# Gate's tanh in halves with an early table load, weight splits moved, and key factors computed head by head

**Trace summary.** One profiled execution on the slowest core, in us unless ns is written; L12 is line 12 of the kernel. 1 busy time (PEld: TensorE's weight loads), 2 busy tenths in 40 slices (PEclk: granted clock), 3 DMA queues, 4 the chain that ended last, 5 costly groups with the idle time before them and its releaser, 6 DMA issues.

```text
span 636.6 us, 8884 instructions; the slowest of 8 cores (630.7 to 636.6 us)
## 1 busy us (share of the span) xinstructions
PE 595.9 (94%) x3388; PEld 458.4 (72%) x3388; DVE 337.5 (53%) x634; ACT 303.4 (48%) x584; POOL 136.6 (21%) x154
## 2 busy tenths in 40 slices
PE   4899999999999897999999998989999999999985
PEld 3688999999999686788888887979973333444420
DVE  4562658877687837562645655448620243652211
ACT  5565475666677636453545645447720212423100
POOL 0380101000000182550821803123320111200000
PEclk9999999999899999999999999999999999999999
DMA  8986466776567236202112048997794999999996
GB/s 251 338 286 198 151 212 193 209 199 197 141 199 219 72 107 193 67 1 68 65 33 101 1 116 247 298 329 252 220 303 136 263 276 289 332 339 321 340 338 195
DMA packets 35786, 128.76 MB, mean 202 GB/s; under 512 B 4000, under 2 KB 4256, under 8 KB 35744
## 3 DMA queue, kind: packets, MB, share of 16 engines
q1 hardware_dynamic: 35744, 128.20, 65.0%
HBM read 127.65 MB, written 0.52 MB: 201 GB/s over the span
## 4 chain that ended last, share of the span: by engine, by line
PE 64%; issue 11%; DMA 8%; DVE 6%; ACT 5%; POOL 4%; SPq 1%; ACTq 0%; DVEq 0%; POOLq 0%
PE bank L1634 18%; PE bank L2005 10%; PE bank L1638 9%; PE bank L1990 5%; DMA raw_c<-in_wob 3%; DMA raw_a<-in_ckv 3%; PE bank L1994 3%; PE bank L1655 2%; PE bank L1657 2%; PE bank L1656 2%; DMA raw_a<-in_wo 2%; POOL rk L540 2%; PE bank L1903 2%; DVE low_a L1042 1%; ACT prob L842 1%
## 5 line engine op out<-in xcount | busy, mean ns | idle before, releaser
L1042 DVE TENSOR_TENSOR low_a<-raw_a,high_a 128x1024 fp32r<-128x1024 f32 x108 | 130.2, 1231 | 66.0 <-ACT high_a L651 65.7
L651 ACT ACTIVATE high_a<-raw_a 128x1024 fp32r<-128x1024 f32 x110 | 112.5, 1053 | 39.0 <-DMA raw_a<-in_wo 25.5
L1634 PE MATMUL bank<-xq,high_a 128*128 128x384 f32 x320 | 95.8, 366 | 0.0
L1634 PE MATMUL bank<-qn,high_a 128*128 128x384 f32 x256 | 74.9, 362 | 3.0 <-DVE x L1398 1.6
L1638 PE MATMUL bank<-xq,low_a 128*128 128x192 f32 x320 | 77.7, 253 | 0.0
L1638 PE MATMUL bank<-qn,low_a 128*128 128x192 f32 x256 | 62.1, 252 | 1.2 <-POOL qn L600 1.2
L1638 PEld LDWEIGHTS bank<-xq,low_a 128*128 128x128 f32 x320 | 61.3, 192 | 0.0
L1634 PEld LDWEIGHTS bank<-xq,high_a 128*128 128x128 f32 x320 | 60.5, 190 | 0.1
L1655 PE MATMUL bank<-high_a,c_hi 128*128 128x512 f32 x128 | 51.1, 400 | 4.1 <-DVE kr_l L1042 2.4
L1634 PEld LDWEIGHTS bank<-qn,high_a 128*128 128x128 f32 x256 | 47.4, 188 | 4.3 <-DVE x L1398 2.5
L1657 PE MATMUL bank<-high_a,c_lo 128*128 128x512 f32 x128 | 50.0, 390 | 0.0
(11 more groups left out here) (280 smaller groups left out, 1141.8 us busy)
## 6 DMA issues: line engine op xcount, KB each, us to landing
raw_a<-in_gate SPq DMA_DIRECT2D x32, 512.0 KB, 4.3
raw_a<-in_wo SPq DMA_DIRECT2D x32, 512.0 KB, 4.9
raw_b<-in_bin SPq DMA_DIRECT2D x30, 512.0 KB, 8.8
raw_c<-in_bin SPq DMA_DIRECT2D x30, 512.0 KB, 10.4
raw_c<-in_wob SPq DMA_DIRECT2D x18, 512.0 KB, 19.0
raw_b<-in_wob SPq DMA_DIRECT2D x14, 512.0 KB, 19.2
raw_a<-in_qup SPq DMA_DIRECT2D x12, 512.0 KB, 4.3
raw_a<-in_ckv SPq DMA_DIRECT2D x10, 512.0 KB, 15.5
```

The source lines that it names most:

```text
L651: return nc.scalar.activation(dst, src, ACT.Copy)
L1042: return nc.vector.tensor_tensor(dst, src, high.bitcast(F32), ALU.subtract)
L1634: return nc.tensor.matmul(dst[:, 0:2 * WIN].rearrange("p (a w) -> p a w", a=2), w_hi[:, cols], both, start=first, stop=last)
```

**Starting point.**

| what | value |
|---|---|
| three timed runs | 643.99, 660.12, 642.16 us |
| the profiled execution's own time | 638.63 us |
| its span on the slowest core | 636.6 us |
| TensorE matmuls busy | 595.9 us (94%) |
| VectorE, ScalarE, GpSimd busy | 53%, 48%, 21% |
| window 156 to 163 us | TensorE busy 4.88 of 7.00 us, granted clock 0.82; ScalarE busy 6.91 |
| window 163 to 206 us | TensorE busy 43.00 of 43.00 us, granted clock 0.99 |
| window 262 to 281 us (heads 2 to 5) | TensorE busy 17.77 of 19.00 us, GpSimd 16.93 |
| window 568 to 612 us | DMA engines busy 1.00, 331 GB/s |
| the gate's two tanh | 1.49 us each, from 157.4 and 213.8 us |
| the gate's last multiply (L1222) on VectorE | 1.76 us, from 215.3 us |
| GpSimd, second group: `rk` starts; `kr_s` of head 6 ends | 261.50 us; 274.16 us |

**Computes.**

```python
def mla_mixer(h, cos, sin, w_in, g_qa, w_q_up, g_kva, w_kv_up, g_qn, g_kn, w_o):
    B, S, _ = h.shape
    proj = h @ w_in
    c_q, c_kv, k_rope, gate = jnp.split(
        proj, [MLA_Q_LORA, MLA_Q_LORA + MLA_KV_LORA, MLA_Q_LORA + MLA_KV_LORA + MLA_ROPE], axis=-1)
    q = (rms_norm(c_q, g_qa) @ w_q_up).reshape(B, S, MLA_HEADS, MLA_QK)
    kv = (rms_norm(c_kv, g_kva) @ w_kv_up).reshape(B, S, MLA_HEADS, MLA_NOPE + MLA_V)
    k_nope, v = jnp.split(kv, [MLA_NOPE], axis=-1)
    ...
    q = rms_norm(q, g_qn)
    k = rms_norm(k, g_kn)
    ...
    o = dense_causal_attention(q, k, v).reshape(B, S, MLA_WIDTH)
    return (o * jax.nn.silu(gate)) @ w_o
```

**Change tried.** The first tanh of the gate is issued as two halves, after gate chunks 9 and 10, and a one-column tanh into `den`, a buffer not yet in use, stands right after the position tables so that the table is loaded there. The second tanh, also in halves, goes from before the first keys to behind key tiles 0 and 1, each half behind one weight split that also used to come before the keys; VectorE's part of the splits and its last gate multiply move with them. The splits of head 1 go to head 2, those of head 2 to head 5 and those of head 5 to head 6. The power for `rk` is taken for one head (128x4) before that head's scaling, where it was taken for four heads (128x16) at once.

```diff
@@ -28,7 +28,7 @@
 BAND = 128
 WIN = OWN + BAND
 Q_TILES = ((0, OWN, S - P), (OWN, P, S))
-UNITS_BY_HEAD = {1: 8, 2: 10, 5: 12, 9: 14, 10: 16, 13: 18, 14: 20}
+UNITS_BY_HEAD = {2: 8, 5: 10, 6: 12, 9: 14, 10: 16, 13: 18, 14: 20}
 EPS = 1e-6
 THETA = 500000.0
 NEG = -1e30
@@ -576,17 +576,15 @@
             factors(F_C, TT)
             factors(F_Q, 2)
 
-            def key_factors(g):
+            def key_factors(g, e):
                 pool.wait_ge(s_kmean, g + 1)
-                v = k_mean[:, :, :].rearrange("p t h -> p (t h)")
-                inverse_root(rk[:, g % 2, :, :].rearrange("p t h -> p (t h)"), v, TT * A_GRP).then_inc(s_rk, 1)
+                inverse_root(rk[:, g % 2, :, e], k_mean[:, :, e], TT).then_inc(s_rk, 1)
 
             def scaled_keys(h):
 
                 g = h // A_GRP
-                if h % A_GRP == 0:
-                    key_factors(g)
-                    pool.wait_ge(s_rk, g + 1)
+                key_factors(g, h % A_GRP)
+                pool.wait_ge(s_rk, h + 1)
                 if h >= 2:
                     pool.wait_ge(s_ktr, 2 * h - 2)
                 at = h % A_GRP * NOPE
@@ -731,11 +729,13 @@
                     copy(sin_t[:, q * TW:(q + 1) * TW], bank[4 + q][:, 0:TW])
                     copy(cos_t[:, q * TW:(q + 1) * TW], bank[4 + q][:, TW:2 * TW]).then_inc(s_tab, 1)
 
-            def gate_tanh(b):
+            def gate_tanh(b, half):
                 act.wait_ge(s_gm, b + 1)
                 if b:
                     act.wait_ge(s_gate, 1)
-                nc.scalar.activation(th[:, :, :], gate[:, 8 * b:8 * b + 8, :], ACT.Tanh, scale=0.5).then_inc(s_th, 1)
+                at = 8 * b + 4 * half
+                nc.scalar.activation(th[:, 4 * half:4 * half + 4, :], gate[:, at:at + 4, :], ACT.Tanh,
+                                     scale=0.5).then_inc(s_th, 1)
 
             def latents_high(j):
                 act.wait_ge(s_cn, j + 1)
@@ -778,6 +778,7 @@
                 if j == 3:
                     latent_query_squares(j)
                     tables_out()
+                    nc.scalar.activation(den[:, 0:1], gains[:, 0:1], ACT.Tanh)
                     square(kr_sq[0:ROPE, :], kr0[0:ROPE, :]).then_inc(s_krsq, 1)
 
             for j in range(KD):
@@ -789,8 +790,8 @@
                 if j == 3:
                     act.wait_ge(s_cqn, 1)
                     copy(cq[:, :, 0:WIN], cq_raw[:, :, :]).then_inc(s_cqh, 1)
-                if j == 9:
-                    gate_tanh(0)
+                if j in (9, 10):
+                    gate_tanh(0, j - 9)
                 for i in queries_after(j):
                     splits(end_qup(i))
                     second_half(queries_at[i])
@@ -803,7 +804,6 @@
                         head_pair_rotated(i // 3 - 1)
             queries_gained(Q_CHUNKS - 1)
             head_pair_rotated(PAIRS_A - 1)
-            gate_tanh(1)
 
             def keys(g):
 
@@ -813,6 +813,9 @@
                     if g or t:
                         act.wait_ge(s_kss, TT * g + t)
                     square(k_sq[:, :], key_bank(g, t)[:, :]).then_inc(s_kc, 1)
+                    if g == 0 and t < 2:
+                        splits(unit("kup", 0) + RING_A - 2 + t)
+                        gate_tanh(1, t)
 
             def keys_high(h):
                 act.wait_ge(s_ktr, 2 * h + 1)
@@ -827,7 +830,7 @@
                     tile_ready(act, "vup", s_v, g, t)
                     copy(v_tok[:, t, :], value_bank(g, t)[:, :]).then_inc(s_va, 1)
 
-            splits(unit("kup", 0) + RING_A - 1)
+            splits(unit("kup", 0) + RING_A - 3)
             act.wait_ge(s_cl, KL)
             act.wait_ge(s_ql, A_HEADS)
             keys(0)
@@ -1217,7 +1220,7 @@
 
             def gate_silu(b):
 
-                dve.wait_ge(s_th, b + 1)
+                dve.wait_ge(s_th, 2 * b + 2)
                 v = gate[:, 8 * b:8 * b + 8, :]
                 nc.vector.scalar_tensor_tensor(out=v, in0=th[:, :, :], scalar=1.0, in1=v, op0=ALU.add,
                                                op1=ALU.mult).then_inc(s_gate, 1)
@@ -1255,7 +1258,7 @@
                     rest(cq[:, :, WIN:2 * WIN], cq_raw[:, :, :], cq[:, :, 0:WIN]).then_inc(s_cql, 1)
                 if j == 8:
                     gate_scaled(0)
-                if j == 10:
+                if j == 11:
                     gate_silu(0)
                 for i in queries_after(j):
                     splits(end_qup(i))
@@ -1276,7 +1279,6 @@
             queries_low(Q_CHUNKS - 2)
             queries_low(Q_CHUNKS - 1)
             head_pair_low(PAIRS_A - 1)
-            gate_silu(1)
 
             def keys(g):
 
@@ -1286,6 +1288,10 @@
                     dve.wait_ge(s_kc, TT * g + t + 1)
                     nc.vector.tensor_reduce(k_ss[:, t, :], k_sq[:, :].rearrange("p (h d) -> p h d", d=NOPE), AX_X,
                                             ALU.add).then_inc(s_kss, 1)
+                    if g == 0 and t < 2:
+                        splits(unit("kup", 0) + RING_A - 2 + t)
+                    if g == 0 and t == 2:
+                        gate_silu(1)
                 dve.wait_ge(s_kss, TT * g + TT)
                 nc.vector.scalar_tensor_tensor(out=k_mean[:, :, :], in0=k_ss[:, :, :], scalar=1.0 / QK,
                                                in1=kr_mean[:, :].unsqueeze(2).to_broadcast([P, TT, A_GRP]),
```

**Predicted.** TensorE was taken as busy 94% of the span, so only its idle stretches could be won back. The terms -3.1 - 2.0 + 1.0 + 0.2, about -4 us, from 643 us gave 639.2 us, range 635.5 to 644.5.

**After the run.** The changed kernel took 639.32 us (median of 5, 638.28 to 655.41) against 643.22 us for the kernel before on the same chip. The forecast was 639.2 us.

A forecast was written before the change was run, and what follows sets the result against it.

The forecast's parts named there:

- First tanh: At the gate, TensorE's 2.12 us wait for `q_g` and about 1.2 us of slowed clock nearly all go: 3.1 us less.
- First keys: Before key tile 2, the 1.73 us wait for `k_sq` and some short waits go: 2.0 us less.
- Head 3: At its key factor, where TensorE already waits 1.03 us, the extra GpSimd power costs 1.0 us more.
- Later groups: Key factors of three groups: the earlier first factor returns as a wait at head 6; nothing won, 0.2 us lost.
- Moved head splits: Weight splits moved to later heads fall beside full key tiles and are worth nothing.
- what follows only shifts along: The DMA-paced part after the heads has its loads released by the heads, so it shifts along; no size of its own.

**Why the prediction was right.**

The time was 3.7 us lower where about 4 were forecast, 639.3 us for 639.2. The main cause is that three idle stretches of TensorE were taken out: 2.12 us behind the gate's first tanh, 1.73 us in front of the third key tile, and 2.38 us in front of the second key group's second tile. The powers by head and the early table load took a part of it back, 1.1 us of the third stretch among it, as the wait just ahead of it grew by that much. In the traces TensorE is 4.61 us ahead at the start of layer 0's output projection, on the mean of the eight cores. The first two waits were forecast, the third was not. The total came out this close partly by luck: one missed gain and several missed costs were of like size.

- **First tanh, forecast 3.1 us less: mechanism right, cost missed.** With the tanh in halves and the table loaded early, the wait for `q_g` was gone, and so was the fall of the granted clock from 2.4 to 1.2 GHz that followed it on four of eight cores (mean 0.83 over 10 us, 1.00 on the others). From the first to the last query sum TensorE gained 2.87 us on the mean; the fall was taken as 1.2 us on every core and was 1.6 us on four of them. The load was taken to cost nothing where it went, and this step failed: ScalarE itself still idled 1.21 us afterwards, but VectorE, which follows its splits, had only 0.63 us to spare before `diag`, and TensorE's wait for that grew from 0.32 to 1.16 us. Net, 2.0 us. With the tanh whole and no early load, in the otherwise changed kernel, both waits were as before; the ratio to the kernel before was 0.9959 (0.9944 to 0.9973) in place of 0.9943 (0.9926 to 0.9961), which the noise doesn't separate, so this gain is shown by the traces and not by the time. The Trainium skill (ScalarE: Activation LUTs, "What ACT_TABLE_LOAD costs") gives 1283 ns for the load itself, and the traces agree, 1.28 us. It adds about 1380 ns of drain to each switch; no such gap shows here, where the one-column tanh begins at 94.62 us behind a load from 93.33 for 1.28.

- **First keys, forecast 2.0 us less: right.** Taking the two splits, the tanh and the multiply out from before the first keys brought head 0's transposes 2.28 us forward. With them put back the wait for `k_sq` was 1.80 us, the first transposes came 2.26 us later, and the ratio was 0.9971 (0.9958 to 0.9983).

- **Head 3, forecast 1.0 us more: right.** Its wait for `kr_s` went from 1.03 to 2.14 us. Not forecast: the clock fell behind this longer wait on four of eight cores, and these took 19.4 to 19.5 us to head 4's transposes where the other four took 17.9.

- **Later groups, where the early factor was to win nothing and lose 0.2 us: right in mechanism, but the 0.2 falls on each of the three groups.** GpSimd works without a pause from the group's first factor to `kr_s` of its third head. Three powers of 1.02 us and the gaps behind them replace one of 2.91, and the wait of 1.23 us at the first head became one of 1.44 at the third, in all three groups. With the power taken for four heads at once again in the changed kernel the ratio was 0.9898 (0.9879 to 0.9916), 0.45% or 2.9 us better than the change as made. So this part is a loss, and the change is faster in spite of it.

- **Moved head splits, forecast worth nothing: wrong.** The argument was that they stand beside full key tiles. But each engine works through its program in a fixed order: two splits (1.99 us on ScalarE, 2.36 on VectorE) stood ahead of `k_hi`, `k_lo` and `kr_l` of head 3, and TensorE's second key tile needs the bank that `kr_l` reads. Moved alone in the kernel before, they removed the wait of 2.38 us and gave 0.9968 (0.9952 to 0.9984). In the changed kernel they are worth less, since the longer `kr_s` wait of head 3 already covers 1.1 us: 1.6 us on the four cores whose clock stayed up, nothing on the four where it fell, 0.8 us on the mean at the start of the output projection. With these splits put back the ratio was 0.9927 (0.9910 to 0.9944), so the time shows no gain from them there.

- **The forecast that what follows only shifts along: in the traces only in part.** The changed kernel was 4.61 us ahead at the start of the output projection and 2.91 at its end. Every variant that was ahead lost something there, 0.3 to 1.7 us. All are measured against one execution of the kernel before, so if that one was quick there, the same loss would show in each. In the changed kernel the granted clock also fell inside the output projection on three cores, which took 85.8 to 86.4 us for it; the other five took 84.2 to 85.0, and the kernel before, where it fell on none, 81.9 to 84.5. By these figures that is about 0.5 of the 1.7 us on the mean. ScalarE idled 25.5 us before and 27.8 us after for the `wo` weights from HBM, on the slowest core of each, which fits a stage that is partly paced by its loads, but this wasn't isolated. Whether the rest belongs to the change or to the two executions stays open.

**What to carry to other kernels.**

Price a moved instruction by what stands behind it in its engine's fixed order, not by whether the engine has idle time nearby: the list of TensorE's idle stretches should be gone through whole, and each traced back through the releasing engine's program, before a part of a change is called free. When a power or a reciprocal is cut up for latency, count the calls that the same engine must finish before the consumer that comes last; here three small calls took 3.1 us where one large took 2.9, and the wait only moved down the line. Parts of a change that trade waits with each other should be judged alone and together: the same edit cost nothing measurable in one kernel and 0.45% in the other.

**What the hardware showed.**

As an estimate, GpSimd's power costs about 0.4 us plus 0.16 us for each element along the free axis, worked out from 1.02 us for 128x4, 1.63 for 64x8 and 2.90 for 128x16. All sixteen powers of `rk` took 1.00 to 1.03 us, although one power of 128x4 on other data took 1.92 in both traces; why isn't known.

The granted clock fell from 2.4 to 1.2 GHz on some cores and not on others behind one and the same wait. Windows of the changed kernel around head 3's wait of 2.14 us, core 0 and core 2:

```profile
240.00:250.00 10.00, 8.91 (x37) 7.63 (x38) 5.39 (x11) 6.55 (x13) 2.27 (x4) 0.83 0.49 161
...
240.00:250.00 10.00, 8.48 (x42) 7.17 (x43) 6.31 (x12) 7.13 (x13) 2.70 (x4) 1.00 0.52 176
```

In the changed kernel with the factors by group put back, where no wait of the heads is longer than 1.3 us, no core's clock fell there. The length of the wait alone doesn't decide it: behind the 2.12 us for `q_g` the clock fell on four cores of the kernel before, and behind the longer wait of 2.38 us for `kr_l`, in the same execution, on none.
